# Modulation of the first layer taken pair by pair into its first projection tile

**Trace summary.** How to read it: one execution, slowest core, us unless ns; L and a number is a source line. 1 busy time by engine, 2 the same in 40 slices (tenths; PEclk the granted TensorE clock), 3 DMA queues, 4 the chain that set the end, 5 groups by cost and what they waited for, 6 DMA issues and landing times.

```text
span 2971.1 us, 42113 instructions
## 1 busy us (share of the span) xinstructions
PE 2764.0 (93%) x17280; PEld 2238.3 (75%) x17280; DVE 1957.4 (66%) x2015; ACT 1547.5 (52%) x1993; POOL 365.4 (12%) x235
## 2 busy tenths in 40 slices
PE   6999997999988999999989999989999599999998
PEld 5988876999975666666679788779999466666666
DVE  2165656873438888888843666577534588888886
ACT  5235545324227777777642455543232377777774
POOL 0410110000011211111123011100000201111110
PEclk8999999999998999999999999989999799999999
DMA  7222232222268999999932233122232499999996
GB/s 242 89 85 90 93 92 80 70 80 100 79 221 306 374 375 372 373 375 375 341 125 72 79 107 103 51 90 82 67 104 100 165 316 374 375 371 374 375 372 239
DMA packets 373999, 605.63 MB, mean 204 GB/s; under 512 B 13040, under 2 KB 164720, under 8 KB 373040
## 3 DMA queue, kind: packets, MB, share of 16 engines
q1 hardware_dynamic: 360496, 551.67, 52.6%
q0 software_dynamic: 13312, 51.28, 5.6%
HBM read 572.62 MB, written 30.28 MB: 203 GB/s over the span
## 4 chain that ended last, share of the span: by engine, by line
PE 68%; DMA 14%; DVE 8%; ACT 5%; issue 3%; SPq 1%; DVEq 0%; ACTq 0%; POOLq 0%
PE ps L1351 20%; PE ps L1353 19%; PE ps L1352 19%; DMA m_raw<-in_w 11%; DVE m_lo L1271 2%; PE ps L1542 2%; PE ps L1575 2%; DMA raw<-in_w_ada 1%; ACT probs L546 1%; PE ps L1395 1%; DVE stats L1059 1%; PE ps L1564 1%; DMA xg<-h_rows,token_of_slot 1%; SPq L332 1%; DVE stats L1030 1%
## 5 line engine op out<-in xcount | busy, mean ns | idle before, releaser
L834 ACT CAST m_hi<-m_raw 128x2048 fp32r<-128x2048 f32 x384 | 732.9, 1912 | 292.5 <-DMA m_raw<-in_w 275.5
L1271 DVE TENSOR_TENSOR m_lo<-m_raw,m_hi 128x2048 fp32r<-128x2048 f32 x384 | 861.7, 2284 | 18.0 <-PE ps L1353 12.5
L1351 PE MATMUL ps<-h_hi,w_hi 128*128 128x384 f32 (+2 forms) x1408 | 439.5, 312 | 16.7 <-DVE h_lo L983 9.4
L1352 PE MATMUL ps<-h_lo,w_hi 128*128 128x384 f32 (+2 forms) x1408 | 436.8, 310 | 0.0
L1353 PE MATMUL ps<-h_hi,w_lo 128*128 128x384 f32 (+2 forms) x1408 | 436.8, 310 | 0.0
L1351 PE MATMUL ps<-m_hi,xs_hi 128*80 128x512 f32 x1024 | 406.1, 397 | 3.4 <-DVE xs_lo L1288 3.4
L1352 PE MATMUL ps<-m_lo,xs_hi 128*80 128x512 f32 x1024 | 403.8, 394 | 0.0
L1353 PE MATMUL ps<-m_hi,xs_lo 128*80 128x512 f32 x1024 | 403.2, 394 | 0.0
L1351 PE MATMUL ps<-w_hi,h_hi 128*128 128x256 f32 x960 | 283.0, 295 | 2.8 <-ACT pool_branch L673 1.8
L1351 PEld LDWEIGHTS ps<-h_hi,w_hi 128*128 128x128 f32 x1408 | 267.6, 190 | 22.0 <-issue 21.9
L1352 PE MATMUL ps<-w_lo,h_hi 128*128 128x256 f32 x960 | 273.7, 285 | 0.0
(11 more groups left out here) (292 smaller groups left out, 4632.7 us busy)
## 6 DMA issues: line engine op xcount, KB each, us to landing
m_raw<-in_w SPq DMA_DIRECT2D x384, 1024.0 KB, 10.3
raw<-in_w_in SPq DMA_DIRECT2D x72, 512.0 KB, 6.4
raw<-in_w_ada SPq DMA_DIRECT2D x64, 512.0 KB, 4.7
raw<-in_w_gate SPq DMA_DIRECT2D x48, 512.0 KB, 4.7
ada_in_a<-in_w_ada SPq DMA_DIRECT2D x10, 1024.0 KB, 11.9
raw<-in_w_proj_a SPq DMA_DIRECT2D x16, 512.0 KB, 4.0
raw<-in_w_out SPq DMA_DIRECT2D x16, 512.0 KB, 5.7
x_kept<-x POOLq DMA_DIRECT2D x2, 2560.0 KB, 10.4
```

The source lines that it names most:

```text
L834: nc.scalar.copy(m_hi[:, g % HIS], m_raw[:, g % RAWS]).then_inc(s["m_high"], 1)
L1271: nc.vector.tensor_tensor(m_lo[:, g % LOS], m_raw[:, g % RAWS], m_hi[:, g % HIS].bitcast(F32), ALU.subtract).then_inc(s["msplit"], 1)
L1351: pe.matmul(out, wh, xh, start=first, stop=False, skip_group_check=True)
L1352: pe.matmul(out, wh, xl, start=False, stop=False, skip_group_check=True)
```

**Starting point.**

| | us |
|---|---|
| runs | 2989.21, 2978.73, 2980.21 |
| median | 2980.21 |
| profiled execution, its time | 2972.85 |
| its span | 2971.1 |

**Reference program.**

```
mod = einsum('bd,de->be', silu(cvec), w_ada) + b_ada
sh1, sc1, g1, sh2, sc2, g2 = split(mod, 6)        # 1024 values each
h = rms_norm(x, rms1_g) * (1 + sc1) + sh1
u = h @ w_in                                      # q, k, v, pooling and convolution inputs
```

**Patch.** The ada chunks are loaded as pairs, a shift chunk beside the scale chunk of the same two channel tiles, and the first projection weight chunk is loaded behind the first pair. For each pair PE multiplies the two chunks, ACT copies 512 columns of products out, PE sums and turns them (4 matmuls), DVE forms shift and coefficient of two channel tiles, ACT modulates and rounds both, DVE makes both `h_lo`, and PE multiplies them into the first projection tile. The next pair's products stand ahead of this on PE. The sums of squares no longer go through PE: ACT squares the tokens before they are turned and accumulates along the row, and DVE takes over the copies of the turned tokens.

```diff
@@ SP
-                        sp.dma_start(ada_in_a[:, a] if a < 5 else ada_in_b[:, a - 5], ada_v[0, a])...
+                        sp.dma_start(ada_in_a[:, a] if a < 5 else ada_in_b[:, a - 5], ada_v[0, a // 2 + 4 * (a % 2)])...
+                        if a == 1:
+                            wide(0, in_v[l, POOL0 // CW])
@@ ACT
-            for k in range(KT):
-                act.wait_ge(s["tr_in"], seen("tr_in"))
-                b = 2 * (k % 2)
-                nc.scalar.copy(x[:, k], flat[:, b * 512:b * 512 + TOK]).then_inc(s["tr_out"], 1)
-            act.wait_ge(s["tr_out"], seen("tr_out", KT))
-            squares(0, KT)
+            act.wait_ge(s["x_in"], 32)
+            for t in range(TT):
+                if t:
+                    act.wait_ge(s["sq"], t)
+                nc.scalar.activation(squares_out[:], xtok[:, t], ACT.Square, accum_out=st[:, 28 + t:29 + t]).then_inc(s["sq"], 1)
...
+            def row_of_pair(i):
+                act.wait_ge(s["ada"], seen("ada"))
+                if i:
+                    act.wait_ge(s["ada_t"], i)
+                nc.scalar.copy(ada_rows[0][:], ps[:, 4 + i % 2, :]).then_inc(s["ada_row"], 1)
...
-                    ada_out(0, (0, 1, 2, 3))
+                    row_of_pair(0)
                     split_high(0, 0)
+                    for i in range(4):
+                        act.wait_ge(s["mods_first"], i + 1)
+                        for k in (2 * i, 2 * i + 1):
+                            modulate(k, 0)
+                        for k in (2 * i, 2 * i + 1):
+                            h_high(k)
+                        if i < 3:
+                            row_of_pair(i + 1)
+                    split_high(1, 1)
@@ DVE
+                    for k in range(KT):
+                        dve.wait_ge(s["tr_in"], seen("tr_in"))
+                        b = 2 * (k % 2)
+                        nc.vector.tensor_copy(x[:, k], flat[:, b * 512:b * 512 + TOK]).then_inc(s["tr_out"], 1)
+                    dve.wait_ge(s["tr_out"], KT)
+                    dve.wait_ge(s["sq"], TT)
+                    row_root()
+                    row_inverse()
+                    pair_mods(0)
+                    dve.wait_ge(s["r_spread"], 1)
+                    row_times(0)
+                    row_times(1)
+                    split_low(0, 0)
+                    for i in range(4):
+                        if i < 3:
+                            row_times(2 * i + 2)
+                            row_times(2 * i + 3)
+                        h_low(2 * i)
+                        h_low(2 * i + 1)
+                        if i < 3:
+                            pair_mods(i + 1)
@@ PE
+                    ada_pair(0)
+                    sum_of_pair(0)
+                    spread("r_ready", 1, 6, "r_spread")
+                    wait_split(0)
+                    wait_set(0)
+                    for i in range(1, 4):
+                        if i >= 2:
+                            pe.wait_ge(s["mods_first"], i - 1)
+                        ada_pair(i)
+                        feature_by_k(0, 0, "hready", (2 * i - 2,))
+                        sum_of_pair(i)
+                        feature_by_k(0, 0, "hready", (2 * i - 1,))
+                    feature_by_k(0, 0, "hready", (KT - 2, KT - 1))
```

More of the change, by code:

```diff
@@ L971, in _, with h_low @@
                 nc.vector.tensor_reduce(st[:, 0:2], rs[:].rearrange("p (a k) e -> p a (k e)", a=2), AX.X, ALU.add).then_inc(s["lam_a"], 1)
[L972 to L981, removed]
+                def h_low(k):
@@ L982, in _, with pair_mods @@
                     dve.wait_ge(s["row_c"], seen("row_c"))
                     nc.vector.tensor_tensor(h_lo[:, k], mm_[:, k], h_hi[:, k].bitcast(F32), ALU.subtract).then_inc(s["hready"], 1)
+                def pair_mods(i):
+                    dve.wait_ge(s["ada_t"], seen("ada_t"))
+                    link(nc.vector.tensor_tensor(mods_of[0][:, 0:16, :].rearrange("p (s m) c -> p s m c", s=2)[:, :, 2 * i:2 * i + 2, :].rearrange("p s m c -> p s (m c)"),
+                                                 ps[:, 4 + i % 2, 0:8].rearrange("p (s m) -> p s m", s=2), bias_first[:, :, 4 * i:4 * i + 4], ALU.add))
+                    for c in range(2):
+                        ins = nc.vector.scalar_tensor_tensor(coef[:, 2 * i:2 * i + 2, c], mods_of[0][:, 8 + 2 * i:10 + 2 * i, c], 1.0,
+                                                             small_at("rms1")[:, 2 * i:2 * i + 2], ALU.add, ALU.mult)
+                    ins.then_inc(s["mods_first"], 1)
@@ new lines, in _ @@
+                if l == 0:
+                    link(nc.vector.tensor_copy(bias_first[:].rearrange("p s (m c) -> p (s m) c", c=2),
+                                               small_at("b_ada")[:, 0:16].unsqueeze(2).to_broadcast([P, 16, 2])))
+                    for k in range(KT):
[19 more added lines that the diff above has]
+                            pair_mods(i + 1)
+                    dve.sem_inc(s["mods_ready"], 1)
+                else:
+                    norm(l)
+                    row_times(0)
+                    row_times(1)
+                    for k in range(KT):
+                        if k + 2 < KT:
+                            row_times(k + 2)
+                        h_low(k)
@@ L1372, in feature_split, with feature_by_k @@
                 ins.then_inc(s["proj"], 1)
-            def feature_by_k(slot, u, sem):
-                for k in range(KT):
+            def feature_by_k(slot, u, sem, ks=range(KT)):
+                for k in ks:
                     pe.wait_ge(s[sem], seen(sem))
@@ L1462, in _, with ada_pair, sum_of_pair @@
             for l in range(DEPTH):
[L1463 to L1472, removed]
[L1473 to L1475 removed]
+                def ada_pair(i):
+                    ada_ahead((4, 5, 4, 5), (ada_in_a, ada_in_b), 2 * i, 2 * i + 2)
+                def sum_of_pair(i):
+                    pe.wait_ge(s["ada_row"], seen("ada_row"))
+                    ada_sum(ps[:, 4 + i % 2, 0:8], ada_rows[0], 4).then_inc(s["ada_t"], 1)
+                if l == 0:
+                    seen("sq", TT)
+                    ada_pair(0)
[11 more added lines that the diff above has]
+                    feature_by_k(0, 0, "hready", (KT - 2, KT - 1))
+                else:
+                    squares_sums("ss")
+                    turn_sums()
+                    spread("r_ready", 2 * l + 1, 6, "r_spread")
                 seen("raw_full0", 96)
@@ L1479, in _ @@
                     for u in range(2):
-                        wait_split(u)
-                        wait_set(u)
-                        if (i, u) == (0, 0):
+                        if (l, i, u) != (0, 0, 0):
+                            wait_split(u)
+                            wait_set(u)
+                        if (l, i, u) == (0, 0, 0):
+                            pass
+                        elif (i, u) == (0, 0):
                             pe.wait_ge(s["mods_ready"], 2 * l + 1)
```

20 lines of the change are left out of this document (13 added, 7 removed).

**Effect.** Change in run time: -0.38%.

| | before | changed |
|---|---|---|
| median of 20 runs, us | 2985.45 | 2973.84 |
| lowest to highest | 2978.62 to 2994.73 | 2966.33 to 2982.83 |
| profiled execution, its time | 2972.85 | 2966.33 |
| its span | 2971.1 | 2964.5 |

The ratio is 0.9962, interval 0.9951 to 0.9973: 11.3 us faster, 8.1 to 14.6. The forecast was 2973, by way of a gain of 7 us on a median that then stood at 2980.21 from three runs.

A forecast was written before the change was run, and what follows sets the result against it. TensorE, busy 93% of the span, was taken as the bound, with time winnable where idle or slow. Second tile 7.7 us earlier, less 0.4 for the clock, taken as 7 off 2980.21: 2973 us, range 2963 to 2985.

The forecast's parts named there:

- The start of the first pair: Head: last DVE token copy at 21.2 us, products to 23.1, `w_lo` to 29.4; ACT's squares hidden under the copies.
- The clock at the first pair: TensorE at 1.2 GHz at 29.4 us after idling, back during first channel tile; second pair's sums end at 36.7.
- The pairs: Interleaved ada pairs: a dependent chain, not the loads, sets a period of 7.1 us per pair.
- T3: End of the last pair's sums in the head, forecast at 51.0 us.
- (a): Interleaved stretch stays at 1.2 GHz, 12.0 us per pair, second tile at 73.4, 6 us late: 2986; chance 0.08.
- (b): Only the loads bound the interleaved stretch: second tile at 53.0, gain of 14 us: 2966; chance 0.06.
- The second tile: Second projection tile starts at 59.6 us, against 67.27, the second weight chunk's split being last by 0.3.
- The second clock fall: Between sixth and seventh channel tile the clock may fall, starting the second tile 1.1 us later; four in ten, 0.4.
- whatever moves it moves the rest: From the second projection tile's start to the end: an earlier start carries all later work along; gain taken as 7 us.
- Rival (c): Behind the head: a later wait not released by this stretch takes the gain back, 2980; chance 0.14.
- the chances: Whole kernel: a change under 0.5% (15 us) hardly measurable; faster 0.07, same 0.90, slower 0.03.

The follow-up runs named there:

- warm: Changed kernel plus unread products in TensorE's two idle stretches of the head: ratio to before 0.9960, second projection tile at 57.30 us.
- sums_ahead: Changed kernel with each pair's sums directly behind its products, channel tiles behind them, second weight chunk split earlier: ratio to before 0.9955, second projection tile at 57.68 us.
- weights_last: Changed kernel with the first projection weight chunk loaded behind all ada chunks: ratio to before 1.0016, second projection tile at 73.97 us.
- sums_and_warm: Changed kernel with sums ahead of channel tiles, three unread products in the idle stretch and products earlier: ratios to before 0.9959, 0.9965; second tile at 54.23, 54.12 us.
- rows_only: Kernel before with only the row sums moved to ACT and the turned-token copies to DVE: ratio to before 0.9986, second projection tile at 65.81 us.
- products_ahead: Changed kernel with the second pair's products ahead of the wait for the first weight chunk's low part: ratio to before 0.9968, second projection tile at 61.58 us.
- before_third: Kernel before, unchanged, profiled a third time: second projection tile at 66.91 us, span 2979.9 us.

**Why the prediction was right, and where not.**

- **The start of the first pair.** Last copy 21.3 (20.47 and 0.83), forecast 21.2; products to 23.3, forecast 23.1; `w_lo` ready near 29.5, forecast 29.4. ACT's squares took 1.06 and 0.19 for the read of the sum (forecast 1.11 in all), five in 6 us, and ended at 18.3, still under the copies. Right.
- **The clock at the first pair.** Idle from 25.7 to 29.5, fallen when the products start, back in the first channel tile, sums of the second pair over at 36.25, forecast 36.7. Right, and the `warm` run prices both falls together at 2.9 us.
- **The pairs.** Forecast 7.1 us, chain and not loads; measured 7.14 twice, each step of the round waiting for the one before it. Right as a reading of this kernel; `sums_ahead`, which takes a step out of the chain, did not bring the pairs closer together, as TensorE's list then took 7.2. T3, the end of the last sums, at 50.53, forecast 51.0. Rivals (a) and (b) fell: 60.23 against 73.4 and 53.
- **The second tile.** Forecast 59.6 by the split being last by 0.3 us. In this kernel that step was wrong: DVE's `w_lo` ended at 58.68 (56.39 and 2.29) and TensorE at 59.95. The second clock fall, given four in ten and 0.4 us, came in all three profiles and made the last 24 matmuls last 5.12 us instead of 3.58, so TensorE was last by 1.3. The start is 9.70 behind T3, the price that the prediction had set for that case; what it had low was the chance. In `weights_last`, where the clock stayed up in the same pause, the two ends came level, 73.67 and 73.73, and the tile followed T3 by 8.40 against a forecast of 8.6. The start, 60.2 to 60.9, is within the sum's own error all the same.
- **The end.** This step failed: "whatever moves it moves the rest". The head gave 6.2 us (mean of three profiles against three, 66.7 and 60.5), the timed gain is 11.3 with an interval from 8.1 that leaves 7 out. The spans of these six profiles differ by 8.4 in the mean (2976.9 and 2968.4), so 2.2 us came behind the head: attention, which I took to be carried along unchanged, was 4.1 us shorter and its second occurrence 2.0, mostly by clock, the last stage was 3.3 longer, and the rest took back 0.6. The timed runs list their mean granted clock: 0.9711 for 42 of the changed kernel and 0.9697 for 93 of the one before. What the slow clock costs is time times what the mean lacks to 1.00, 85.9 and 90.5 us, so some 4.6 us less (an estimate from these means), of which 2.3 lie in the head (10.0 us at 1.2 GHz there instead of 14.7, halved). Head and clock together make some 8.5 of the 11 to 14 us that the three comparisons show; the rest has no cause here. Rival (c), that a later wait takes the gain back, pointed to the right place with the wrong sign here; in `sums_and_warm` it holds, where 6 us more of head did not arrive.
- **The number.** 2973 against 2973.84 owes something to chance: the gain was forecast 4 us too small, and the three runs of before stood 5 us under the median of 20. The two errors cancel. Nor is a change of 0.4% out of reach of the measurement, as the chances had it: 20 runs on each side tell 11.3 us from none.

What stays open: the 3 us and more of timed gain that neither head nor clock accounts for. Nearly every version has some: against the mean head of before (66.7), `rows_only` gained 0.9 us of head and 4.2 timed, `products_ahead` 5.1 and 9.6, `warm` 9.4 and 11.9, `sums_ahead` 9.0 and 13.4, and `weights_last` lost 7.3 and 4.8; only the two runs of `sums_and_warm` have none. All of them contain the move of the row sums, so a gain from that part somewhere behind the head is a rival that the timing does not exclude; its profile shows none. Open too is why the changed kernel's attention stage fell into the short form twice in three. Those two stages began at 135.25 and 135.29 us and the long one at 135.90, but that of `products_ahead` began at 136.60 and was short (664.7), so its start alone does not decide. And open is the 3.3 us that the last stage lost in all three.

**What to carry to other kernels.**

A load stream that ends in a serial tail is worth interleaving only if everything the interleaved work needs is loaded early too: in this order of PE's list the one weight chunk moved forward decides between 6 to 7 us gained and 7 us lost in the head. Work the pace out as a chain per piece, from the end of one piece's first step to the end of the next; a step of 1.8 us that is not needed in that chain can stand behind it, but ask what the engine's own list then takes: here it took as long as the chain. Below half a percent, look at the granted clock stage by stage in several profiles before crediting a gain or a loss to the edit.

**What the runs showed of the hardware.**

- A short idle stretch can be enough for a fall and need not be: TensorE stood still for 2.46 us between the sixth and seventh channel tile (52.4 to 54.83) and the next matmuls ran at 1.2 GHz, in all three profiles of the changed kernel; the same 2.46 us left the granted clock at 1.00 in `weights_last`. Waits of 0.60 us one and two pairs earlier, with products ahead of them, did not lower it.
- Products of 32 rows and 256 columns kept the clock at 2.4 GHz where they filled the gap (`warm`); sums of two columns, back to back for 6.9 us, did not bring it back before, nor did channel tiles with such sums between them, from 31.6 us on, before the stretch from 38 to 40 in `products_ahead`. In `before_third` the granted clock fell while such sums ran back to back, from 38.90 to 43.25 us: 1.00 from 38 to 40, 0.95 from 40 to 42, 0.50 from 42 to 44. The Trainium skill, "TensorE: Matmul & The Clock Gate", section "HAM oscillation — how this bites in real kernels", says to keep TensorE supplied so that waits between groups do not restart it slow; `warm` agrees for the head (2.9 us); whether the whole kernel is faster for it, its ratio of 0.9960 cannot tell.
- One kernel's runs span 16 us (before: 2978.62 to 2994.73), and in the profiled executions the time at the slow clock accounts for most of it: from the second tile to the end the six profiles in the table lie 11.4 us apart, and 4.6 us once half of the time at 1.2 GHz is taken off.
